# Lower expert's rows added during the last block, and two pairs of PSUM banks for the latents

## The diff under test

The order of a token's two rows is now by expert number (`hot_hi` marks the higher expert), so that the lower one is never in the last expert's blocks. ScalarE signals twice: `lo_stored` when all blocks but the last have landed, `all_stored` when the last has. After the first signal, GpSimd gathers the lower rows of all eight tiles into eight buffers, after the second the higher rows of four tiles, and of one more for each tile that is done. VectorE adds the lower rows right after the last block's output, in layer 0 those of tiles 4 to 6 inside the latent stage. The residual is loaded in two parts of four tiles, the first before the last split of down weights is awaited. In layer 0 the folding of `w_dq` and `w_dkv` and the build of `shift_2` move ahead of or between the last stores. The latents of even and odd tiles use banks (2, 3) and (6, 7), the query product comes before the key/value product, and `norm_tile(1)` moves ahead of `combine(2)`.

```diff
+LATENT_BANKS = ((2, 3), (6, 7))
...
         xnT = [[at(f"xnT{u}{n}", 24576 + 2048 * u + 1024 * n, KD, P, dt=F32R) for n in range(2)] for u in range(2)]
-        w_dkv = at("w_dkv", 28672, KD, KVR + ROPE)
+        w_dkv = at("w_dkv", 0, KD, KVR + ROPE)
...
                     sp.dma_start(w_dq[:], a["w_dq"][0].rearrange("(k p) n -> p k n", p=P)).then_inc(aw_in[1], 16)
-                for n in range(3):
-                    sp.wait_ge(m.lo[n], (m.n_down + PIECES if n == 2 else m.n_split) + PIECES * NE)
-                for i in range(NT):
-                    sp.dma_start(xr[:, i, :], x_res[m.l][i * P:(i + 1) * P, :]).then_inc(x_back, 16)
+                for n in range(2):
+                    sp.wait_ge(m.lo[n], m.n_split + PIECES * NE)
+                for i in range(4):
+                    load_residual(m, i)
+                if m.l == 0:
+                    sp.wait_ge(m.lo[2], m.n_down + PIECES + PIECES * NE)
+                    sp.dma_start(w_dkv[:], a["w_dkv"].rearrange("(k p) n -> p k n", p=P)).then_inc(aw_in[0], 16)
+                sp.wait_ge(x_back, 16 * (NT * m.l + 4))
+                for i in range(4, NT):
+                    load_residual(m, i)
+            def load_residual(m, i):
+                sp.dma_start(xr[:, i, :], x_res[m.l][i * P:(i + 1) * P, :]).then_inc(x_back, 16)
...
-            sp.wait_ge(m.all_out, m.turn)
-            sp.dma_start(w_dkv[:], a["w_dkv"].rearrange("(k p) n -> p k n", p=P)).then_inc(aw_in[0], 16)
+            sp.wait_ge(m.all_out, m.all_stored)
             uq = a["w_uq"][0].rearrange("(k p) (h n) -> p k h n", p=P, h=NH)
...
             load_experts(m)
-            sp.wait_ge(m.all_out, m.turn)
+            sp.wait_ge(m.all_out, m.lo_stored)
...
-            def gather(m, i):
+            def gather(m, i, high):
+                d = (d_lo, d_hi)[high][:, i:i + 1] if m.l else route_back[:, i, 2 + high:3 + high].bitcast(I32)
+                if high and i >= 4:
+                    pool.wait_ge(m.x, m.n_x + i - 3)
+                elif high:
+                    pool.wait_ge(rows_got[i], 48 * m.l + 16)
+                pool.indirect_dma_start(m.got_hi[i % 4] if high else m.got_lo[i], None, sorted_rows, bass.IndirectOffsetOnAxis(ap=d, axis=0)
+                                        ).then_inc(rows_got[i % 4] if high or i < 4 else rows_got_lo, 16)
+            def first_gathers(m):
+                pool.wait_ge(m.all_out, m.lo_stored)
                 if m.l == 0:
                     pool.wait_ge(mine_in, 32)
-                for n in range(2):
-                    d = (d_lo, d_hi)[n][:, i:i + 1] if m.l else route_back[:, i, 2 + n:3 + n].bitcast(I32)
-                    buf = 2 * (i % m.depth) + n
-                    if i >= m.depth:
-                        pool.wait_ge(m.x, m.n_x + i - m.depth + 1)
-                    pool.indirect_dma_start(m.bufs[buf], None, sorted_rows, bass.IndirectOffsetOnAxis(ap=d, axis=0)
-                                            ).then_inc(rows_got[i % 4 if m.l else buf], 16)
+                for i in range(NT):
+                    gather(m, i, False)
+                pool.wait_ge(m.all_out, m.all_stored)
+                for i in range(4):
+                    gather(m, i, True)
...
             roots_and_scatter(layers[0])
-            pool.wait_ge(layers[0].all_out, 1)
+            first_gathers(layers[0])
...
-            for i in range(NT + 3):
+            for i in range(NT + 2):
                 if i < NT:
-                    gather(layers[0], i)
-                if 1 <= i <= NT:
-                    last_roots(2 * NT, i - 1)
-                if i >= 3:
-                    q_roots(i - 3)
+                    last_roots(2 * NT, i)
+                if i + 4 < NT:
+                    gather(layers[0], i + 4, True)
+                if i >= 2:
+                    q_roots(i - 2)
             roots_and_scatter(layers[1])
-            pool.wait_ge(layers[1].all_out, 2)
-            for i in range(4):
-                gather(layers[1], i)
+            first_gathers(layers[1])
             for i in range(NT):
...
                 if i + 4 < NT:
-                    gather(layers[1], i + 4)
+                    gather(layers[1], i + 4, True)
...
                 store(total)
...
                 store(total)
+                act_e.wait_ge(m.rows_in, 16 * total + 32)
+                act_e.wait_ge(m.rowsT_l, total + 1)
+                act_e.wait_ge(m.y_out, 16 * total + 16)
+                nc.scalar.activation(sm[:, 40:41], sm[:, 40:41], ACT.Copy).then_inc(m.all_out, 1)
+                if m.l == 0:
+                    act_e.wait_ge(aw_in[1], 16)
+                    act_e.wait_ge(mod_ok, 3)
+                    for k in range(KD):
+                        fold(0, k)
                 store(total + 1)
+                if m.l == 0:
+                    act_e.wait_ge(aw_in[0], 16)
+                    for k in range(KD):
+                        fold(1, k)
                 act_e.wait_ge(m.y_out, 16 * total + 32)
-                act_e.wait_ge(m.rows_in, 16 * total + 32)
+                act_e.wait_ge(m.all_out, m.lo_stored)
                 nc.scalar.activation(sm[:, 40:41], sm[:, 40:41], ACT.Copy).then_inc(m.all_out, 1)
...
                 act_e.wait_ge(ssq_ok, squared.n)
-                nc.scalar.activation(scratch[:, 0:KVR], ps[:, 2, 0:KVR], ACT.Square, accum_out=sm[:, 0:1])
-                nc.scalar.activation(scratch[:, KVR:KVR + QR], ps[:, 3, 0:QR], ACT.Square, accum_out=sm[:, 1:2]).then_inc(a_ss, 1)
+                kv_bank, q_bank = LATENT_BANKS[i % 2]
+                nc.scalar.activation(scratch[:, 0:KVR], ps[:, kv_bank, 0:KVR], ACT.Square, accum_out=sm[:, 0:1])
+                nc.scalar.activation(scratch[:, KVR:KVR + QR], ps[:, q_bank, 0:QR], ACT.Square, accum_out=sm[:, 1:2]).then_inc(a_ss, 1)
...
-            act_e.wait_ge(aw_in[1], 16)
-            act_e.wait_ge(mod_ok, 3)
-            for k in range(KD):
-                fold(0, k)
-            act_e.wait_ge(aw_in[0], 16)
-            for k in range(KD):
-                fold(1, k)
...
                 ch(V.tensor_tensor(sM_all[:, c], s, mask, ALU.mult))
+                numbered, hot = rt[:, 6, 0:nt * NE], hot_hi[:, c]
+                ch(V.tensor_tensor(by_expert(numbered), by_expert(mask), each_tile(expert_no[:], nt), ALU.mult))
+                ch(V.tensor_reduce(one(0), by_expert(numbered), AX_X, ALU.max))
+                ch(V.tensor_tensor(by_expert(hot), by_expert(numbered), one(0).unsqueeze(2).to_broadcast([P, nt, NE]), ALU.is_equal))
                 dve.wait_ge(m.mask, m.mask_late if t0 else m.mask_early)
...
                 ch(V.tensor_tensor(pos_all[:, c], pos_all[:, c], mask_all[:, c], ALU.mult))
-                ch(V.tensor_reduce(pos_hi[:, t], by_expert(pos_all[:, c]), AX_X, ALU.max))
+                work = rt[:, 6, 0:(t1 - t0) * NE]
+                ch(V.tensor_tensor(work, pos_all[:, c], hot_hi[:, c], ALU.mult))
+                ch(V.tensor_reduce(pos_hi[:, t], by_expert(work), AX_X, ALU.add))
                 ch(V.tensor_reduce(pos_lo[:, t], by_expert(pos_all[:, c]), AX_X, ALU.add))
...
+                ch(V.tensor_tensor(s_hi, sM_all, hot_hi, ALU.mult))
+                ch(V.tensor_tensor(s_lo, sM_all, s_hi, ALU.subtract))
+                for part, w in ((s_hi, w_hi), (s_lo, w_lo)):
+                    ch(V.tensor_reduce(w[:], by_expert(part), AX_X, ALU.add))
...
                 hidT()
+                if l == 0:
+                    for k in range(KD):
+                        fold_low(0, k)
                 dve.wait_ge(m.down, total + 1)
...
                 output()
+                if l == 0:
+                    ch(V.memset(shift_2[:], 0.0))
+                    ch(V.tensor_copy(shift_2[:, :, 0:1], mod(1, 0, 0, KD).unsqueeze(2)))
+                    V.tensor_copy(shift_2[:, :, 32:33], mod(1, 0, 0, KD).unsqueeze(2)).then_inc(mod_ok, 1)
+                    dve.wait_ge(mine_in, 32)
+                dve.wait_ge(x_back, 16 * (NT * l + 4))
+                for i in range(4):
+                    add_lower(m, i)
                 dve.wait_ge(x_back, 16 * NT * (l + 1))
+                if l == 0:
+                    add_lower(m, NT - 1)
+                else:
+                    for i in range(4, NT):
+                        add_lower(m, i)
+            def add_lower(m, i):
+                if i < 4:
+                    dve.wait_ge(rows_got[i], 48 * m.l + 16)
+                else:
+                    dve.wait_ge(rows_got_lo, 16 * 4 * (m.l + 1))
+                add_rows(m, i, m.got_lo[i], 0, xr[:, i, :])
+            def add_rows(m, i, rows_of, n, dst):
+                w = (w_lo, w_hi)[n][:, i:i + 1] if m.l else route_back[:, i, n:n + 1]
+                op = V.scalar_tensor_tensor(dst, rows_of, w, xr[:, i, :], ALU.mult, ALU.add)
+                if n:
+                    op.then_inc(m.x, 1)
+                else:
+                    ch(op)
...
-                if m.l == 0:
-                    dve.wait_ge(mine_in, 32)
```

(94 more changed lines are left out.)

## The computation

```python
for l in range(DEPTH):
    h = modulate(x, norm1_g[l], sh1, sc1)
    if l < N_A:
        mix = conformer_conv(h, ...)
    else:
        # ckv = rms_norm(x, kv_in_g) @ w_dkv; latent = rms_norm(ckv[..., :256]); k_rope from the other 64
        k_nope, k_rope, v = shared_kv(x, kv_in_g, w_dkv, kv_norm_g, w_ukv, cos, sin)
        cq = rms_norm(h @ w_dq[j], q_norm_g[j])
        q = (cq @ w_uq[j]).reshape(...)
        mix = mla_attention(...) @ w_o[j]
    x = x + g1 * mix
    h = modulate(x, norm2_g[l], sh2, sc2)
    x = x + g2 * moe_ffn(h, ...)   # sum over the two experts of weight * (silu(h Wg) * (h Wu)) Wd
return rms_norm(x, final_g)
```

## Baseline

| | |
|---|---|
| median of three runs | 2197.68 us |
| profiled execution, its own time | 2199.82 us |
| span of its trace | 2198.1 us |
| TensorE busy | 1920.2 us, 87% |
| VectorE busy | 1381.0 us, 63% |
| ScalarE busy | 909.8 us, 41% |
| GpSimd busy | 123.3 us, 6% |
| TensorE busy, in tenths, slices 19 to 22 (989.1 to 1208.9 us) | 6, 6, 7, 7 |
| granted clock, in tenths, the same slices | 8, 7, 8, 8 |
| moved by DMA, the same slices | 262, 134, 58, 22 GB/s |
| last slice: TensorE busy, granted clock, DMA | 0, 5, 279 GB/s |

### Its profile

One profiled execution on the slowest core, in us unless ns is written; L12 is line 12 of the kernel. 1 busy time (PEld: TensorE's weight loads), 2 busy tenths in 40 slices (PEclk: granted clock), 3 DMA queues, 4 the chain that ended last, 5 costly groups with the idle time before them and its releaser, 6 DMA issues. The chain is left out here.

```text
span 2198.1 us, 26900 instructions
## 1 busy us (share of the span) xinstructions
PE 1920.2 (87%) x9153; PEld 1506.3 (69%) x9154; DVE 1381.0 (63%) x2048; ACT 909.8 (41%) x1337; POOL 123.3 (6%) x180
## 2 busy tenths in 40 slices
PE   2999998799499999996677899998994999999980
PEld 2677798455388888884666677776552888888870
DVE  4787697235766877765444656564347576758775
ACT  4421022222356766653222444443112465657651
POOL 0000010002100000000310000000003000000005
PEclk9999999899699999998788899999996999999995
DMA  6687684023667877777310000004216676759877
GB/s 222 218 291 270 249 278 176 21 61 126 239 243 294 341 292 286 292 286 262 134 58 22 7 12 17 7 7 161 78 50 259 255 286 235 301 218 370 308 265 279
DMA packets 165901, 427.28 MB, mean 194 GB/s; under 512 B 15740, under 2 KB 33409, under 8 KB 165761
## 3 DMA queue, kind: packets, MB, share of 16 engines
q1 hardware_dynamic: 137116, 319.81, 40.1%
q10 hardware_dynamic: 15274, 54.63, 6.6%
q0 software_dynamic: 13440, 51.91, 6.5%
HBM read 347.10 MB, written 79.22 MB: 194 GB/s over the span
## 5 line engine op out<-in xcount | busy, mean ns | idle before, releaser
L1425 DVE TENSOR_TENSOR w_l<-raw,w_h 128x1024 fp32r<-128x1024 f32 x392 | 453.6, 1219 | 31.1 <-ACT w_h L845 29.5
L845 ACT ACTIVATE w_h<-raw 128x1024 fp32r<-128x1024 f32 x392 | 382.9, 1048 | 154.8 <-PE ps L1750 85.5
L1750 PE MATMUL ps<-w_h,rowsT_h 128*128 128x512 f32 x768 | 306.1, 399 | 4.7 <-DVE rowsT_l L1482 4.7
L1750 PE MATMUL ps<-w_h,rowsT_l 128*128 128x512 f32 x768 | 301.5, 393 | 0.0
L1750 PE MATMUL ps<-w_l,rowsT_h 128*128 128x512 f32 x768 | 300.8, 392 | 0.0
L1750 PE MATMUL ps<-w_h,hidT_h 128*128 128x512 f32 x400 | 161.7, 404 | 12.2 <-DVE hidT_l L1486 12.2
L1750 PE MATMUL ps<-ring,hT_h 128*128 128x512 f32 x512 | 163.7, 401 | 7.2 <-DVE hT_l L1136 7.1
L1750 PEld LDWEIGHTS ps<-w_h,rowsT_h 128*128 128x128 f32 x768 | 145.4, 189 | 34.4 <-DVE rowsT_l L1482 5.5
L1750 PEld LDWEIGHTS ps<-w_h,rowsT_l 128*128 128x128 f32 x768 | 145.2, 189 | 31.5
L1750 PEld LDWEIGHTS ps<-w_l,rowsT_h 128*128 128x128 f32 x768 | 145.5, 189 | 29.2
L1750 PE MATMUL ps<-w_h,hidT_l 128*128 128x512 f32 x400 | 157.5, 394 | 0.0
(11 more groups left out here) (331 smaller groups left out, 3014.0 us busy)
## 6 DMA issues: line engine op xcount, KB each, us to landing
raw<-in_exp_w_gate SPq DMA_DIRECT2D x64, 1024.0 KB, 8.3
raw<-in_exp_w_up SPq DMA_DIRECT2D x64, 1024.0 KB, 7.6
raw<-in_exp_w_down SPq DMA_DIRECT2D x64, 1024.0 KB, 9.6
ada_t<-in_ada_wT SPq DMA_DIRECT2D x96, 512.0 KB, 5.3
rows<-sorted_rows ACTq DMA_DIRECT2D x52, 512.0 KB, 6.1
sorted_rows<-y_sb ACTq DMA_DIRECT2D x52, 512.0 KB, 6.7
sorted_rows<-rt POOLq DMA_DIRECT2D x8, 2240.0 KB, 9.7
xr<-in_x SPq DMA_DIRECT2D x16, 512.0 KB, 10.5
```

Source lines behind the costliest of these rows:

```text
L845: nc.scalar.activation(part_h[n][:, c, :], raw[n][:, c, :], ACT.Copy).then_inc(m.hi[n], 1)
L1425: V.tensor_tensor(part_l[n][:, c, :], raw[n][:, c, :], part_h[n][:, c, :].bitcast(F32), ALU.subtract).then_inc(m.lo[n], 1)
L1750: return nc.tensor.matmul(dst, w, x, start=first, stop=last)
```

## Timing with the edit

Faster: a run takes 2.3% less time than it did.

The changed kernel takes 2147.25 us (median of four runs, 2145.96 to 2151.82) against 2198.28 us for the kernel before (median of four runs). The ratio is 0.9774, with a 95% interval of 0.9752 to 0.9797: it is 51 us faster.

A forecast was written before the change was run, and what follows sets the result against it. The prediction took TensorE's wait for VectorE to read the latent banks in layer 1 as the largest cost. It summed 25 + 7 + 4 - 1 = 35 us, from 2197.7 to about 2163 us, range 2150 to 2177.

The forecast's parts named there:

- The failed step: what the pause costs: Latent stage of layer 1: a second pair of banks saves 25 us of TensorE's 27.5 us idle time.
- VectorE's work fits under the product: Latent stage: VectorE's about 7.6 us per tile with one add fits under product and transposes, about 12.7 us.
- Ahead of the stage: Before the latent stage: earlier lower rows, earlier residual and the second tile no longer behind the third save 7 us.
- eat part of the head start: Ahead of the latent stage: about 9 MB moved before the first higher rows, at 262 GB/s, eats much of the head start.
- The tail: Final tail: one gather per tile, about 3.3 us instead of 4.5, against a later first tile; 4 us saved.
- the first tile: Final tail: eight lower adds of 1.3 us ahead of the first higher add delay the first tile by about 3.5 us.
- The routing steps: Mask steps: three more small VectorE operations in each cost about 1 us.
- The three smaller terms: Outside the latent stage: 7 us ahead of it, 4 us in the tail, minus 1 us for the mask steps.
- The way to the other side: Lower gathers delay last store and higher gathers 15 us per layer, latent stage gains nothing: about 2228 us; slower 0.03.

The follow-up runs named there:

- the three other kernels with the new routing: Changed kernel with one pair of banks, 2192.68 us; the same with the pause filled with products, 2175.99 us; changed kernel with lower rows gathered late, 2165.02 us.
- the one with the old routing: Kernel before with only two pairs of banks for the latents and the wait for the tile before last: 2162.24 us, ratio 0.985.

## Review

### Why the prediction was too small

**The main cause.** In the latent stage of layer 1 TensorE multiplied a tile into one pair of PSUM banks and then stood still until VectorE had read it. With two pairs of banks, used in turn by even and odd tiles, that pause is gone, and the products themselves became shorter, because TensorE's clock no longer falls in the pause. The stage shrank from 133.0 to 87.0 us, 46 of the 54 us between the two profiled executions. With one pair and its wait put back into the changed kernel, and nothing else, it took 2192.7 us in place of 2147.3 us.

**The failed step: what the pause costs.** The prediction named the right wait but priced it too low: 25 us, where the stage gave 46 us. It took the idle time of the kernel before, 27.5 us over seven tiles, counted 25 us of it, and kept the product of a tile at its old 10.80 us, which gave 12.7 us from tile to tile; 9.8 us were measured, with a product of 8.2 us. The idle time was the right size: with the wait put back but the pause filled with 20 products that nobody reads, the kernel took 2176.0 us, and its stage 115.0 us against 87.0 us, so 28.0 us are the wait. But the product was not a fixed price. With the pause left empty the stage took 131.3 us: another 16.3 us, and 16.7 us in the medians (2192.7 against 2176.0 us), are the clock. The 48 matmuls behind an empty pause of 3.73 us took 10.19 us, behind a filled one 7.97 us. With the pause empty the granted clock was 1.00 before it, 0.50 in the first 2.5 us of the product, and 1.00 again in its last part; with the pause filled it stayed at 1.00. Over the whole stage it was 0.81 before and 0.95 after: a mixture of the two levels, 1.2 GHz (0.50) and 2.4 GHz (1.00). In the kernel before, the first 24 matmuls of each product took 5.2 to 6.5 us, against 3.76 us where no pause came first, in the kernel before with a second pair of banks. The profile of the kernel before had this in it. The clock of the slices 20 to 22 stood at 7, 8, 8 tenths beside the idle time, and among these matmuls, where the shortest took 302 ns, the longest took 614 ns. The prediction read the duration of a product and did not ask at what clock it ran.

The Trainium skill, "TensorE: Matmul & The Clock Gate", section "A second HAM failure mode: psum-queue depth-cycling", describes this pattern: short idle times between groups of matmuls that cycle through PSUM banks make the clock go back and forth between half and full. The runs here agree, with 10.19 us behind the empty pause against 7.97 us behind the filled one for the same 48 matmuls. Its section "HAM oscillation — how this bites in real kernels" reports for another kernel, after its loop was reordered, that a second set of PSUM buffers brought no further gain; here the second pair brought 45 us, since here the wait for the banks was the pause.

**VectorE's work fits under the product.** The prediction had about 7.6 us of VectorE work a tile with one add, hidden under product and transposes. It is hidden, even under the shorter 9.8 us. This needed the lower rows to be out of the way. With the second pair of banks alone put into the kernel before, most tiles still had two gathers and two adds inside the stage. There TensorE waited 2.60 and 2.05 us for two of the tiles, the stage took 95.3 us and the kernel 2162.2 us. The two parts of the change are worth more together, 51 us, than the 34 us of the banks alone and the 3.5 us of the rest alone. The stage shows 6.6 of these 13.5 us: the rest of the change is worth 8.3 us there with the second pair and 1.7 us without it. The other 7 us are not assigned; the 13 runs of the kernel before alone spread over 12 us.

**Ahead of the stage.** The prediction counted 7 us for the earlier rows and the earlier second tile; 4.2 us were measured, or 4.8 us with the 0.6 us of `shift_q` part that moved into this stretch. Counted from layer 0's last expert output the second normalised tile did come 7.2 us earlier. But its transposes then waited 2.5 us for `xnT` of the first tile, which the prediction had left out. The eight lower gathers did eat part of the head start, as it said: VectorE waited 3.92 us for the last of them. The head start itself was real. With the lower gathers issued only after the last store had landed this stretch was 5.8 us longer.

**The tail.** The prediction counted 4 us, and 8.1 us came. From tile to tile it took 3.2 us in place of 4.5, as forecast. The term that was off is the first tile: it was to be done 3.5 us later, and it was done a little earlier, 17.0 us after the start of the last expert output instead of 17.7 us. The prediction put the time of all eight lower adds ahead of it. The lower gathers started 8.5 us ahead of that output (2088.66 against 2097.16), so four of the eight lower adds ran at once behind the output, while the last store had not landed. A wait that the prediction did not have, 3.3 us for output stores to free the two `fin` buffers, took part of this back. With the gathers started only after the last store the tail took 57.3 us, longer than the 55.1 us before the change.

**The routing steps.** The prediction had 1 us for three more VectorE operations in each mask step. The three took 0.8 us, and in layer 1 the stretch from the last mixing output to the first clearing of `y_sb` grew by 1.0 us. But the kernel reached its first expert output 4.5 us later than before, and the three other kernels with the new routing 5.4 to 6.6 us later, while the one with the old routing lost only 0.3 us. Most of this is again the clock. In layer 0's output projection the same 16 matmuls take 7.03 us, or about 8.2 to 8.7 us when the clock dips. The profiled execution of the kernel before dipped in two of its tiles, that of the changed one in four, and with the transposes ahead of them the dips cost 3.4 and 6.9 us. Whether the new routing brings these dips was not tested.

**Partly luck.** The three smaller terms were counted as 7 + 4 - 1 = 10 us and came as 4.2 + 8.1 - 4.5 = 7.8 us. Each was off by 3 to 4 us, and it is luck that the misses cancelled all but 2.2 us. What put the result outside the range is the latent stage.

**The way to the other side.** The prediction feared that the lower gathers would hold up the last store and the higher gathers by 15 us in each layer. The collision is there, but smaller: the last store took 8.2 us in layer 0 and 7.0 us in layer 1, against at most 4.0 and 2.7 us with the lower gathers issued after it. The early start still brought 18 us over both layers (2165.0 us without it), and the latent stage did not stay at its old pace.

### What to carry to other kernels

Before pricing a wait of TensorE, compare the duration of the same matmuls behind the wait and without one, and look at the granted clock of that stage: the wait's price is its idle time and the slow start of what follows, here 28 and 16 us over seven pauses. To tell the two apart, keep the wait and fill it with matmuls into an unused bank. And a change that removes one limit is priced by the next one: everything in the change besides the banks brought 1.7 us in the latent stage while the banks were the limit, and 8.3 us when they were not.

### What was not expected of the hardware

With one pair of banks, pauses of 3.7 to 4.6 us between products made the next 48 matmuls take 9.3 to 10.7 us instead of 8.0 us, and the cost differed from tile to tile at the same pause of 3.73 us. With the second pair put into the kernel before, a pause of 2.60 us was followed by 24 matmuls in 5.29 us, and one of 2.05 us by the same 24 in 3.76 us, as without a pause. In layer 0 a much shorter gap went with a dip too, but not each time. TensorE's timeline of the changed kernel has the same transposes behind the same gap of 0.54 us, followed once by 16 matmuls in 7.03 us and once in 8.73 us:

```profile
474.01 1.09 PE L1797 MATMUL ps<-ident,v_tok 128*128 128x128 f32 x8 [0.54 <-DVE v_tok L1497]
474.94 7.03 PE L1800 MATMUL ps<-w_out,vT 128*128 128x512 f32 x16
...
511.57 1.09 PE L1797 MATMUL ps<-ident,v_tok 128*128 128x128 f32 x8 [0.54 <-DVE v_tok L1497]
512.50 8.73 PE L1800 MATMUL ps<-w_out,vT 128*128 128x512 f32 x16
```

What decides between the two was not tested.
